# Ordering a three-layer kernel's work along a plan of four engines' time, with q, k and v taken head by head and three steps cut finer

**Profiler page.** The page is one execution under the profiler, slowest core; times in us unless marked ns, Lnnn a source line. Parts: engine busy times, 40 slices in busy tenths (PEclk is TensorE's granted clock), DMA queues, the critical chain, the costliest instruction groups (busy, mean ns, idle before and its releaser), DMA issues.

```text
span 3250.6 us, 27490 instructions
## 1 busy us (share of the span) xinstructions
PE 2676.2 (82%) x9628; PEld 1562.8 (48%) x9628; DVE 1613.5 (50%) x3060; ACT 984.7 (30%) x1796; POOL 1449.0 (45%) x1256
## 2 busy tenths in 40 slices
PE   4887789798999899969999867777777777777778
PEld 2576678566556567746557642223222222222223
DVE  4565654322342242333222387786884488444442
ACT  3543422444455344533224311111111111111111
POOL 1342332232002223201013357777777777777774
PEclk8899999899999999978999989999999999999999
DMA  4322202222001122101012269999999999999997
GB/s 183 113 95 85 96 15 87 69 66 70 20 20 46 59 68 78 47 26 39 14 65 90 72 231 409 409 409 407 409 400 409 409 410 398 408 409 410 409 409 308
DMA packets 183766, 664.52 MB, mean 204 GB/s; under 512 B 20176, under 2 KB 21584, under 8 KB 183504
## 3 DMA queue, kind: packets, MB, share of 16 engines
q0 software_dynamic: 147456, 536.94, 41.5%
q1 hardware_dynamic: 36176, 125.84, 11.8%
HBM read 660.60 MB, written 2.10 MB: 204 GB/s over the span
## 4 chain that ended last, share of the span: by engine, by line
DMA 21%; PE 14%; POOL 8%; DVE 6%; issue 4%; ACT 1%; ACTq 0%; DVEq 0%; POOLq 0%
PE three_banks L923 8%; DMA late_rows<-in_down,p_misc 7%; PE two_banks L923 7%; DMA early_rows<-in_up,p_misc 5%; DMA early_rows<-in_down,p_misc 4%; POOL late_rows L2405 4%; POOL early_rows L2405 4%; DMA late_rows<-in_up,p_misc 4%; DVE late_rows L2333 2%; DVE early_rows L2333 1%; DVE p_scr L1745 1%; DVE p_misc L2299 0%; DMA raw<-in_w_tiles 0%; ACT m_ga L1309 0%; DVE p_misc L2240 0%
## 5 line engine op out<-in xcount | busy, mean ns | idle before, releaser
L2373 POOL TENSOR_TENSOR w_low<-raw,w_high 128x1024 fp32r<-128x1024 f32 (+1 forms) x156 | 379.1, 2432 | 1239.6 <-ACT w_high L1309 1239.5
L923 PE MATMUL three_banks<-late_rows,p_misc 128*128 128x512 f32 x1088 | 537.5, 621 | 162.5 <-DMA late_rows<-in_up,p_misc 124.9
L923 PE MATMUL three_banks<-early_rows,p_misc 128*128 128x512 f32 x960 | 471.3, 619 | 147.1 <-DMA early_rows<-in_up,p_misc 107.3
L923 PE MATMUL two_banks<-x_high,w_high 128*128 128x512 f32 x1168 | 515.0, 441 | 52.0 <-ACT g_dec L1309 17.9
L923 PE MATMUL two_banks<-x_low,w_high 128*128 128x512 f32 x1168 | 474.6, 406 | 0.0
L923 PE MATMUL two_banks<-x_high,w_low 128*128 128x512 f32 x1168 | 473.8, 406 | 0.0
L2333 DVE CUSTOM_DVE_ANT_0 late_rows<-late_rows,two_banks 128x1024 f32<-128x1024 f32 x272 | 329.6, 1218 | 225.7 <-DMA late_rows<-in_down,p_misc 225.6
L923 PEld LDWEIGHTS three_banks<-late_rows,p_misc 128*128 128x128 f32 x1088 | 189.2, 191 | 502.1 <-DMA late_rows<-in_up,p_misc 316.6
L2333 DVE CUSTOM_DVE_ANT_0 early_rows<-early_rows,two_banks 128x1024 f32<-128x1024 f32 x240 | 290.9, 1218 | 206.8 <-DMA early_rows<-in_down,p_misc 197.2
L1309 ACT ACTIVATE p_misc<-const,p_misc 128x128 f32<-128x128 f32 x512 | 190.4, 398 | 623.3 <-PE three_banks L923 593.3
L923 PEld LDWEIGHTS three_banks<-early_rows,p_misc 128*128 128x128 f32 x960 | 166.9, 191 | 436.8 <-DMA early_rows<-in_up,p_misc 276.8
(11 more groups left out here) (331 smaller groups left out, 3171.2 us busy)
## 6 DMA issues: line engine op xcount, KB each, us to landing
raw<-in_w_tiles SPq DMA_DIRECT2D x162, 512.0 KB, 3.5
raw<-in_w_ada_T SPq DMA_DIRECT2D x48, 512.0 KB, 4.3
late_rows<-in_down,p_misc POOLq DMA_INDIRECT x272, 14.6
late_rows<-in_up,p_misc POOLq DMA_INDIRECT x272, 15.0
early_rows<-in_down,p_misc POOLq DMA_INDIRECT x240, 14.3
early_rows<-in_up,p_misc POOLq DMA_INDIRECT x240, 14.8
xT<-in_xT SPq DMA_DIRECT2D x1, 2048.0 KB, 10.9
g_q<-in_w_ada_T SPq DMA_DIRECT2D x1, 2048.0 KB, 16.2
```

What stands on the lines that cost most here:

```text
L923: return e.matmul(o, l, r, start=start, stop=stop)
L2373: e.tensor_tensor(low, raw_tile(slot, n), high.bitcast(F32), ALU.subtract).then_inc(*pool.done(("weights", m), ("raw_free", slot, use)))
```

**Starting point.**

- median of 3 runs: 3256.44 us (3250.95 to 3256.98)
- the profiled execution's own time: 3252.36 us
- its span: 3250.6 us
- TensorE busy, mean granted clock: 2676.2 us (82%), 0.957
- VectorE, ScalarE, GpSimd busy: 50%, 30%, 45%
- HBM traffic: 660.60 MB read, 204 GB/s over the span

**Computes.**

```python
# layer 1: q, k, v, z projected from h; causal conv and silu on q, k, v; 8 heads of 128, chunks of 64 tokens
L = strict_lower((k_beta @ k.T) * decay)            # per head and chunk
u, w = triangular_solve(I + L, [v_beta, k_beta * exp(g)])
attn = lower((q @ k.T) * decay)
def step(S, inp):                                   # over the chunks
    v_new = u_i - w_i @ S
    o = q_i @ S + attn_i @ v_new
    S = S * g_last + k_i.T @ v_new
# layer 2: 16 heads; log_keep = log_sigmoid(-logits), summed over the later keys; weights = exp(...)
# layer 3a: 16 heads, 2 kv heads, window 128, sinks
p = exp(s - m); denom = sum(p) + exp(sink - m); att = (p / denom) @ v
# layer 3b: mLSTM, 8 heads, row maxima and cumulated log gates
num = (qk * w_intra) @ v + w_inter * (C @ q); h = num / max(|den|, exp(-m_t))
# then mixed = sigmoid(gate_a) * att_b + sigmoid(gate_m) * ml_b, w_out, and for each token 8 heads x 16 experts:
out = sum(gate * gelu(x . expert_down[idx]) * expert_up[idx])
```

**Change tried.** The list of items is now made along a plan of time. For every kind of item a table names the engines it uses and for how long; the plan keeps, for each of PE, ACT, DVE and POOL, the time at which it is free, and `add` moves these on and returns when the item's result is there. A background sequence yields until the plan says that its next step can start (`when`, `job`), a little before TensorE's own planned time. `pace` is 1 in all layers (4 in the query projection ahead of the experts; before, 2). q, k, v and their weight tiles go q0, k0, v0, q1, ...; before, two heads of q, then two of k, then two of v. Each half of the recurrence, and each of two softmax lanes, is a sequence of its own. `soft` is split into `soft`, `soft_exp` and `soft_norm`; the decay's exponential is the item `chunk_exp` and the spreading of beta `chunk_beta`, both apart from the products; `chunk_lower` takes `chunk_qk`'s mask product and puts the part that the levels wait for first; `ml_rows` gives its transposes to `ml_columns`, which the linear of the first gate no longer stands behind. All sequences not shown are rewritten in the same way. The arithmetic is the same.

```diff
-    WORK = {"stick_logits": 3, "stick_sums": 7.5, "stick_values": 3, "head_square": 1.5}
+    HOP, SLACK, LINEAR = 0.2, 0.05, 0.705
+    STEPS = {
+        "square": "ACT 0.6", "square_sum": "PE 0.9", "ada_dot": "DVE 1.2", "weight_split": "ACT 1.05 POOL 2.4",
+        "delta_gates_a": "ACT 5", "delta_gates_b": "DVE 4", "delta_gates_c": "PE 1.2 DVE 2.5",
+        "delta_gates_d": "PE 0.6 DVE 0.3 ACT 0.6", "conv": "ACT 0.6 DVE 2.1",
+        "silu_a": "ACT 1.2", "silu_b": "ACT 0.6", "silu_c": "DVE 0.7", "silu_d": "ACT 0.6", "silu_e": "POOL 1.3",
+        "chunk_square": "ACT 1 PE 2", "chunk_norm": "ACT 2.4 DVE 1.4", "chunk_turn": "PE 1.2 DVE 2.1",
+        "chunk_decay": "PE 1 DVE 1.4", "chunk_kk": "PE 1", "chunk_exp": "ACT 1.2", "chunk_qk": "PE 1", "chunk_beta": "PE 1",
+        "chunk_lower": "DVE 4.4", "chunk_first": "PE 0.6 ACT 0.6", "level_a": "PE 1", "level_b": "ACT 0.6 PE 2",
...
     def __init__(self):
         self.items, self.running = [], []
-        self.clock = 0
+        self.free = dict(PE=0.0, ACT=0.0, DVE=0.0, POOL=0.0)
         self.uses, self.turns = [0] * 8, {}
 
-    def add(self, kind, *where):
+    def now(self):
+        return self.free["PE"]
+
+    def steps(self, kind, where=()):
+        if kind == "linear":
+            return [("PE", self.LINEAR * (where[2] - where[1]))]
+        words = self.STEPS.get(kind, "").split()
+        return [(engine, float(us)) for engine, us in zip(words[::2], words[1::2])]
+
+    def add(self, kind, *where, ready=0.0):
+
         self.items.append((kind, where))
-        self.clock += where[2] - where[1] if kind == "linear" else self.WORK.get(kind, 0)
-
-    def until(self, time):
-
-        while self.clock < time:
-            yield
+        for engine, us in self.steps(kind, where):
+            ready = self.takes(engine, us, ready)
+        return ready
+
+    def takes(self, engine, us, ready):
+        self.free[engine] = max(ready, self.free[engine]) + us
+        return self.free[engine] + self.HOP
+
+    def when(self, kind, ready):
+
+        while True:
+            start, early = ready, 0.5
+            for engine, us in self.steps(kind):
+                if engine == "PE":
+                    early = self.SLACK
+                    break
+                start = max(start, self.free[engine]) + us + self.HOP
+            else:
+                start = ready
+            if start <= self.now() + early:
+                return
+            yield start - early
+
+    def job(self, kind, *where, ready):
+
+        yield from self.when(kind, ready)
+        return self.add(kind, *where, ready=ready)
 
     def background(self, *sequences):
         self.running += sequences
 
     def tick(self):
+
+        soon = math.inf
         for g in list(self.running):
-            if next(g, self) is self:
+            wanted = next(g, self)
+            if wanted is self:
                 self.running.remove(g)
+            elif wanted is not None:
+                soon = min(soon, wanted)
+        return soon
+
+    def until(self, time):
+        self.free["PE"] = max(self.free["PE"], time)
 
     def alone(self):
 
         before = len(self.items)
-        self.tick()
+        soon = self.tick()
         if len(self.items) == before:
-            self.clock += 1
+            self.until(soon if soon < math.inf else self.now() + 0.5)
...
     plan = tiles_of("delta_gates", "w_in_a", 4 * D, 16)
-    for pair in range(0, H, 2):
-        for part, what in enumerate("qkv"):
-            plan += [(name, n0, n, plain, (what, pair + i))
-                     for name, n0, n, plain, (what, i) in tiles_of(what, "w_in_a", D * part + P * pair, 2 * P)]
+    for h in range(H):
+        plan += [("w_in_a", D * part + P * h, P, False, (what, h)) for part, what in enumerate("qkv")]
...
-                o.add("linear", m, at, k, x, i == 0, bank, landed[m])
+            for k in range(0, KT, pace[0]):
                 o.tick()
-                at = k
-            o.add("linear", m, at, KT, x, i == 0, bank, landed[m])
+                o.add("linear", m, k, k + pace[0], x, i == 0, bank, landed[m])
             if tiles[m][3]:
                 busy[landed[m][0]] = False
             after(i, bank)
-            o.tick()
...
     def modulation(first, end, late):
         for tile in range(first, end):
             while all(busy):
                 yield
             slot, use = load("ada_load", tile)
-            yield
-            o.add("ada_dot", tile, slot, use, late)
+            yield from o.job("ada_dot", tile, slot, use, late, ready=o.now() + 5)
             busy[slot] = False
-            yield
...
+    def silu(name, h, t):
+        while name == "v" and ("q", h) not in ends:
+            yield
+        for step in ("silu_a", "silu_b", "silu_c", "silu_d", "silu_e"):
+            t = yield from o.job(step, name, h, ready=t)
+        ends[name, h] = t
...
-        while ("v", h) not in seen or (h >= 6 and ("ada", 56) not in seen):
+        while ("v", h) not in ends or ("k", h) not in ends or "gates" not in ends or (h >= 6 and ("ada", 56) not in seen):
             yield
         mine = lambda: o.bank(3 * lane, 3 * lane + 3)
+        t = max(ends["k", h], ends["v", h], ends["gates"])
+        yield from o.when("chunk_square", t)
         b, b2 = mine(), mine()
-        o.add("chunk_square", h, lane, b, b2)
-        yield
-        o.add("chunk_norm", h, lane, b, b2)
-        yield
-        o.add("chunk_turn", h, lane, mine(), mine())
-        yield
-        decay = mine()
-        o.add("chunk_decay", h, lane, decay)
-        yield
-        kk = mine()
-        o.add("chunk_kk", h, lane, decay, kk)
-        yield
-        qk, beta = mine(), mine()
-        o.add("chunk_qk", h, lane, kk, qk, beta)
+        t = o.add("chunk_square", h, lane, b, b2, ready=t)
+        t = yield from o.job("chunk_norm", h, lane, b, b2, ready=t)
+        yield from o.when("chunk_turn", t)
+        o.add("chunk_turn", h, lane, mine(), mine(), ready=t)
+        decay, kk = mine(), mine()
+        spread = o.add("chunk_decay", h, lane, decay, ready=t)
+        yield from o.when("chunk_kk", t)
+        o.add("chunk_kk", h, lane, kk, ready=t)
+        spread = yield from o.job("chunk_exp", h, lane, decay, ready=spread)
+        qk = mine()
+        o.add("chunk_qk", h, lane, qk, ready=t)
         seen.add(("keys", h))
-        yield
-        o.add("chunk_lower", h, lane, qk, beta)
-        yield
-        o.add("chunk_first", h, lane, mine())
-        yield
+        yield from o.when("chunk_beta", spread)
+        beta = mine()
+        t = o.add("chunk_beta", h, lane, beta, ready=spread)
+        t = yield from o.job("chunk_lower", h, lane, kk, qk, beta, ready=t)
+        lower = t - 1.6
+        yield from o.when("chunk_first", lower)
+        x = o.add("chunk_first", h, lane, mine(), ready=lower)
+        xt, mask = x, o.takes("POOL", 1.3, t)
         for level in range(1, LEVELS):
+            yield from o.when("level_a", max(x, mask))
             b = mine()
-            o.add("level_a", h, lane, level, b)
-            yield
-            x, xt = (mine() if level < LEVELS - 1 else None), mine()
-            o.add("level_b", h, lane, level, b, x, xt)
-            yield
-            o.add("level_c", h, lane, level, x, xt)
-            yield
-        o.add("chunk_uw", h, lane, mine(), mine())
+            t = o.add("level_a", h, lane, level, b, ready=max(x, mask))
+            mask = o.takes("POOL", 1.3, t)
+            yield from o.when("level_b", t)
+            b_x, b_xt = (mine() if level < LEVELS - 1 else None), mine()
+            t = o.add("level_b", h, lane, level, b, b_x, b_xt, ready=t)
+            xt = yield from o.job("level_c", h, lane, level, b_x, b_xt, ready=t - 0.8)
+            x = xt - 0.7
+        yield from o.when("chunk_uw", xt)
+        o.add("chunk_uw", h, lane, mine(), mine(), ready=xt)
...
-    for pair in range(0, H, 2):
-        while pair >= 4 and not (("keys", pair - 4) in seen and ("keys", pair - 3) in seen):
-            o.tick()
+    for h in range(H):
+        while h >= 4 and ("keys", h - 4) not in seen:
+            o.alone()
         for name in "qkv":
-            def convolved(i, bank, name=name, pair=pair):
-                o.add("conv", name, pair + i, bank)
-                o.background(silu(name, pair + i))
-            linear(2 * P, "h1", convolved)
+            linear(P, "h1", lambda i, bank: o.background(silu(name, h, o.add("conv", name, h, bank, ready=o.now()))))
...
+                yield from o.when("state_in", t)
+                t = o.add("state_in", j, half, o.bank(0, 4), ready=t)
+            yield from o.when("state_out", t)
+            out = o.bank(0, 4)
+            t = o.add("state_out", j, half, out, o.bank(0, 4) if j < TB - 1 else None, ready=t)
+        seen.add(("recurred", half))
...
-    def softmax(n):
-        o.add("soft", n, *items[n], o.that_bank(0), o.that_bank(1))
-
-    def windowed():
-        softmax(0)
-        yield
```

(208 more changed lines are left out.)

122 lines of the change are left out of this document (47 added, 75 removed), and 5 rows, old and new, of the table STEPS.

**Forecast.** TensorE was taken to bound the kernel up to about 1,900 us, then row gathers the change does not reach. Terms 30 + 10 + 30 = 70 us off 3,256.4 gave 3,186 us, range 3,125 to 3,245.

**Outcome.** The kernel needs nearly the same time, 0.29% less.

The changed kernel takes 3245.42 us (median of 10, 3241.87 to 3252.08) against 3256.45 us (10 runs on the same chip): ratio 0.9971, interval 0.9961 to 0.9981. It is faster by 0.3%, where 2.2% was forecast. Its profiled execution took 3247.91 us, with a span of 3246.0 us.

A forecast was written before the change was run, and what follows sets the result against it.

The forecast's parts named there:

- one way to a loss: Delta stage: plan durations wrong, in-order engines wait for something late, some 40 us idle added, about 3,296 us; slower: chance 0.10.
- the delta stage gives 40 us: Delta stage: 30 of 40.9 us of copy and level-result waits back, about 10 us more from smaller waits and clock.
- the attention and mLSTM stage gives 30 us: Attention and mLSTM stage: linears cover softmax, copy and gate-row waits; 30 of 45.7 us back.
- stick-breaking has little idle and gives nothing: Stick-breaking stage: little idle, so no gain expected.
- a less interrupted clock: Delta stage: together with the smaller waits, a less interrupted clock gives about 10 us.

**Why the prediction was wrong.**

The forecast was 3,186 us, 70 us less than before; 3245.4 us came, 11 us less.

**The main cause.** The plan's order made three stages longer that the forecast counted as unchanged or as winners, and they gave back nearly all that it won elsewhere. Cut at the linears, five stretches of the trace are shorter by 82.4 us and three longer by 77.8 us: the gated norm of layer 1 by 20.7, stick-breaking by 17.9, the mLSTM heads by 39.2. With the order of the kernel before put back in these three stages alone the kernel took 3179.3 us, ratio 0.977, and the three stages took 98.4, 274.2 and 275.4 us, as before the change (97.8, 275.8, 277.3). That is 66 us below the changed kernel. It is also close to the time forecast for the changed kernel, in part by luck: of the gain in that trace 16.7 us lie in the delta stage, where 40 were forecast, 35.9 in the softmax stage, where 30 were, and the rest is spread over the other stretches.

**The step that failed** is the sum itself: it has terms for waits that the plan could fill and none for waits that the plan would make. The forecast saw one way to a loss, engines waiting in the delta stage for steps that come later than the plan's durations say; that stage did not get slower, and the losses lay elsewhere.

- **Forecast: the delta stage gives 40 us, 30 from the waits for the level copies and results (40.9 us together) and 10 from smaller waits and the clock.** The term was too large; the stage gave 16.2. The waits that it named did fall by 26.3 us (to 14.1 and 0.5), but new ones came (14.1 us for VectorE's `g_dec`, 10.0 us of issue ahead of linear matmuls), so from 100 us to the z linear TensorE's idle time fell only from 71.0 to 56.7 us. The q, k, v linears are over 23 us earlier, at 333 instead of 356 us, and behind them the chunk steps run by themselves for 161 us, before 154 us: idle for 25.1 us instead of 28.0, but busy for 136.3 us at a granted 0.89 instead of 126.2 at 0.93.
- **Forecast: the attention and mLSTM stage gives 30 us.** This was two stages, and the wait of 36.1 us was a sum over both (28.0 and 8.1 us). The stretch from 1400 to 1500 us, from which the stage was judged, was the uncovered end of the first and the start of the second. The windowed softmax with the gate rows won 49.0 us, more than forecast: TensorE's idle time fell from 40.5 to 2.5 us, since the linears now last as long as the softmax items, and its clock rose from 0.93 to 0.99. With the softmax order put back alone this part took 238.9 us instead of 204.5, and the kernel 3273.7 us, 28 us more; the other 14.6 us belong to the gate rows, whose wait of 9.6 us a linear now covers. The mLSTM heads behind it lost 39.2 us.
- **Forecast: stick-breaking has little idle and gives nothing.** It lost 17.9 us. It did have little idle, 20.1 us of 275.8, and the hand-made pacing was why: it spread its 16 linear tiles so that they ended with the heads: 3.9 us were left behind the last linear. The plan places a linear whenever no head step is ready, used the tiles up at 1009.8 us, and then 61.9 us of head chains had no cover. The idle time of the stage rose from 20.1 to 37.4 us.
- **The gated norm was not looked at.** Its steps used to go in two rounds (all sums, all rests) and became one chain per head. The plan lets a step without TensorE work be placed up to 0.5 us early, and a result counts as there 0.2 us after TensorE's planned end, so the rest of head 0 is placed at once, ahead of the sum of head 1, and engines take work strictly in order. It takes 6.34 us a head instead of 3.48. With only this put back the kernel took 3227.9 us, 17.6 us less.
- **Forecast: a less interrupted clock.** It came in the softmax stage, and the opposite over the whole: 0.940 over the execution instead of 0.957. In the mLSTM stage the clock fell from 0.96 to 0.83 with TensorE idle for 22.9 us of 316.5, before 17.8 of 277.3. There the head steps are matmuls on 8 or 64 rows or with 64 or 128 columns. Before, up to three k of a linear, nine matmuls of 128 x 512, stood between two groups of them; the plan puts one k there.

A stretch of such head steps in the kernel after (from:to length, PE, PEld, DVE, ACT, POOL busy, granted clock, DMA share, GB/s):

```profile
1450.90:1485.00 34.10, 32.63 (x90) 20.42 (x88) 5.12 (x13) 1.96 (x4) 0.00 (x0) 0.50 0.00 1
```

TensorE counts as busy for 32.63 us of the 34.10 and is at 1.2 GHz, the lower of its two levels, throughout. The same 82 matmuls of the first two heads' state steps, with the linear matmuls between them, took 30.63 us at 0.54 in the kernel after and 21.66 us at 1.00 in the kernel before. With the plan kept and only the linears of this stage cut into pieces of three k, they took 26.07 us at 0.82, with 24 linear matmuls among them instead of 9; both kernels enter this stretch at the low level. So in this stretch the spacing decided how soon the clock came back. In that kernel the first 110 us of the stage were granted 0.91 instead of 0.75, but the plan then put more heads behind the last linear and the one run took 3292.6 us. Letting the heads' steps stand as close as their inputs allow went the other way: 0.66 there and 3297.4 us with pieces of one k, 0.78 and 3255.4 us with three. A stage that had been dense just before is not the reason: with the softmax stage put back to its old, thinner order the mLSTM stage still took 312.0 us at 0.85.

The Trainium skill, page "TensorE: Matmul & The Clock Gate", Part 1, says that a hardware block sets the clock "based on how busy the PE has been recently", to one of two levels. The two levels agree with the 0.50 and 1.00 of these stretches. Busy time as the profile counts it does not tell the level here: TensorE was busy for 32.63 us of 34.10 at 0.50, and between 200 and 300 us of the kernel before for 81.61 us of 100 at 0.93.

**What stays open.** In the mLSTM stage the changed kernel has both a low clock and a tail of 28.0 us behind the last linear (with the old order, 5.3). The edit that took the tail away also moved the heads together, so their shares were not separated. No kernel had stick-breaking or the mLSTM stage put back alone; their shares are read from the stage lengths of the kernel with all three put back. Which property of the narrow matmuls keeps the clock low, rows, columns or the transposes among them, was not tried either.

**What to carry to other kernels.**

When a list scheduler replaces a hand-made order, cut both traces at the same landmarks and compare stage by stage: here a sum near zero was 82 us won and 78 us lost, and putting back the stages that lost kept most of the win. Independent linears that cover latency chains are a stock: look at when they run out beside the chains. The softmax stage won where they now last to its end, and stick-breaking lost where they no longer did. Where small matmuls are mixed with large ones, read the granted clock next to the busy share, and count how many large ones stand between the small: here 24 instead of 9 brought the clock back sooner.

**What the runs showed of the hardware.**

In the kernel with pieces of three k in the mLSTM stage its last heads had no linear beside them, and TensorE was granted 0.50 for 134.4 us on end while it was busy for 99.66 us of them. In the stretch at 0.50 of the changed kernel the 128 x 512 matmuls of a linear start 0.43 us apart, and 0.23 us apart at the full level, with records of 0.63 us and 0.39 us. So a stage can lengthen with hardly a wait to be seen: the mLSTM stage grew by 39.2 us, of which 34.1 us are TensorE's busy time and 5.1 us its idle time.
